# Hybrid attention and ConvFFN layer on eight cores: who reads the tail tokens' up-projection out of PSUM

## What was changed

ScalarE copies the AT chunk to an SBUF tile (two buffers) and that copy frees the PSUM bank. VectorE forms the same two weighted operations from the copy, and its second operation now signals the halo directly.

```diff
+        ATR = [T("ATR%d" % i, [128, 2, NT], F32) for i in range(2)]
...
 # ScalarE, linear(c)
+                elif kind == "AT":
+                    a.wait_ge(s_lf, c + 1)
+                    if x >= 2:
+                        a.wait_ge(s_ahalo, x - 1)
+                    a.copy(out=ATR[x % 2][:, :, :], in_=bank(b)[:, 0:2 * NT].rearrange("p (a t) -> p a t", a=2)).then_inc(e, 1)
...
 # VectorE, linear(c)
                 elif kind == "AT":
-                    v.wait_ge(s_lf, c + 1)
-                    at = bank(b)[:, 0:2 * NT].rearrange("p (a t) -> p a t", a=2)
+                    at = ATR[x % 2][:, :, :]
+                    v.wait_ge(s_le[c % 2], c // 2 + 1)
                     v.tensor_scalar(out=AHALO[:, x, :, :], in0=at, scalar1=FLAG[:, 0:1], scalar2=None, op0=ALU.mult).then_inc(s_ah1, 1)
                     v.wait_ge(s_ah1, x + 1)
                     v.scalar_tensor_tensor(out=AHALO[:, x, :, 2:NT], in0=at[:, :, 0:NT - 2], scalar=FLAG[:, 1:2], in1=AHALO[:, x, :, 2:NT],
-                                           op0=ALU.mult, op1=ALU.add).then_inc(e, 1)
-                    v.wait_ge(e, c // 2 + 1)
-                    v.sem_inc(s_ahalo, 1)
+                                           op0=ALU.mult, op1=ALU.add).then_inc(s_ahalo, 1)
```

## What the kernel has to compute

```python
x = x + jnp.concatenate([out_a, out_b], axis=-1) @ w_out[l]      # spatial gating heads, forgetting attention heads
x = x + conv_ffn(rms_norm(x, norm_ffn_g[l]), w_up[l], w_conv[l], b_conv[l], w_down[l])

def conv_ffn(h, w_up, w_conv, b_conv, w_down):
    a = h @ w_up                                                  # 1024 -> 2 * 2816
    a = causal_depthwise_conv(a, w_conv, width=3) + b_conv        # reads two positions before each
    g, val = jnp.split(a, 2, axis=-1)
    return (jax.nn.silu(g) * val) @ w_down
```

## Baseline

| | |
|---|---|
| time, median of 3 runs (lowest to highest) | 2950.51 us (2891.87 to 2960.29) |
| profiled execution, its own time | 2887.5 us |
| its span on the slowest core (all cores) | 2885.7 us (2864.7 to 2885.7) |
| TensorE matmuls busy | 2392.2 us, 83% |
| VectorE busy | 1854.2 us, 64% |
| ScalarE busy | 1790.3 us, 62% |
| GpSimd busy | 634.1 us, 22% |
| chain that ended last | PE 47%, DVE 18%, issue 18%, ACT 10% |
| first AT readout to the last one | 866.1 to 1115.7 us |
| the two AT operations of VectorE | 22 each, medians 242 and 246 ns |

### Its profile

How to read it: one execution, slowest core, us unless ns; L and a number is a source line. 1 busy time by engine, 2 the same in 40 slices (tenths; PEclk the granted TensorE clock), 3 DMA queues, 4 the chain that set the end, 5 groups by cost and what they waited for, 6 DMA issues and landing times.

```text
span 2885.7 us, 66217 instructions; the slowest of 8 cores (2864.7 to 2885.7 us)
## 1 busy us (share of the span) xinstructions
PE 2392.2 (83%) x21326; PEld 1140.3 (40%) x21326; DVE 1854.2 (64%) x3449; ACT 1790.3 (62%) x2347; POOL 634.1 (22%) x650
## 2 busy tenths in 40 slices
PE   3788888883677778998999898999889899998876
PEld 1344444442433333443444444444444444444422
DVE  4666667661345555389459837955983795498594
ACT  3455555530365555777778777877887887786231
POOL 1000000000111111244224323422442443242110
PEclk9899999995678888999999999999999999999998
DMA  9776666627422322153225324432532443253220
GB/s 269 206 216 209 209 207 214 211 82 263 170 74 85 102 76 94 50 167 127 94 84 174 111 72 138 147 104 66 185 108 80 136 152 102 60 185 100 82 94 30
DMA packets 233837, 384.91 MB, mean 133 GB/s; under 512 B 18704, under 2 KB 181008, under 8 KB 230304
## 3 DMA queue, kind: packets, MB, share of 16 engines
q1 hardware_dynamic: 233216, 380.10, 42.1%
q10 hardware_dynamic: 288, 0.59, 0.1%
HBM read 319.15 MB, written 61.47 MB: 132 GB/s over the span
## 4 chain that ended last, share of the span: by engine, by line
PE 47%; DVE 18%; issue 18%; ACT 10%; SPq 3%; DMA 2%; DVEq 1%; ACTq 0%; POOL 0%; POOLq 0%; PEldq 0%
PE PS L1542 9%; PE PS L1532 8%; PE PS L1429 8%; PE PS L1449 7%; ACT PT L800 5%; PE PS L1490 4%; PE PS L1278 4%; DVE Y L1116 3%; DVE Y L1111 3%; PE PS L1273 3%; ACT MASKH L790 1%; DMA KH<-ksc 1%; DVE Y L1105 1%; ACT DUMP L591 1%; PE PS L1258 1%
## 5 line engine op out<-in xcount | busy, mean ns | idle before, releaser
L800 ACT ACTIVATE PT<-PS 128x1024 bf16<-128x1024 f32 (+3 forms) x1152 | 1077.8, 986 | 376.6 <-PE PS L1429 308.2
L1532 PE MATMUL PS<-HT,WR 128*128 128x512 bf16 x2816 | 760.4, 395 | 108.6 <-DVE AHALO L1150 55.5
L1220 POOL TENSOR_TENSOR VP<-VR,WG 128x520 bf16<-128x520 bf16 x288 | 410.4, 1425 | 1468.9 <-PE PS L1449 781.4
L1449 PEld LDWEIGHTS PS<-VP,PT 128*128 128x128 bf16 x8832 | 396.1, 100 | 374.2 <-issue 258.4
L1449 PE MATMUL PS<-VP,PT 128*128 128x65 bf16 x8832 | 478.8, 198 | 15.3 <-DVE OB L1051 15.3
L1429 PE MATMUL PS<-QR,KR 64*128 64x512 bf16 (+2 forms) x2304 | 368.9, 389 | 94.8 <-ACT PT L800 91.9
L1235 POOL COPY AG<-AHALO 128x2 f32<-128x2 f32 x352 | 218.5, 626 | 660.1 <-DVE Y L1116 313.3
L1532 PEld LDWEIGHTS PS<-HT,WR 128*128 128x128 bf16 x2816 | 235.2, 100 | 314.8 <-issue 154.0
L1542 PE MATMUL PS<-WD,ACTT 128*128 128x512 bf16 x1408 | 352.1, 380 | 8.1 <-DVE ACTT L1093 6.6
L1033 DVE TENSOR_TENSOR VP<-VR,WG 128x520 bf16<-128x520 bf16 x288 | 210.0, 731 | 201.4 <-PE PS L1449 194.4
L1273 PE MATMUL PS<-WIN,HTA 128*128 128x512 bf16 (+1 forms) x1600 | 272.7, 324 | 14.1 <-ACT HTA L612 14.1
(11 more groups left out here) (160 smaller groups left out, 1909.3 us busy)
## 6 DMA issues: line engine op xcount, KB each, us to landing
WR<-wusc SPq DMA_DIRECT2D x176, 512.0 KB, 3.7
VR<-vsc SPq DMA_DIRECT2D x288, 130.0 KB, 3.1
KR<-ksc SPq DMA_DIRECT2D x288, 128.0 KB, 3.2
XA<-x SPq DMA_DIRECT2D x15, 2048.0 KB, 12.9
WST<-w_up SPq DMA_DIRECT2D x44, 512.0 KB, 6.6
WR<-wosc SPq DMA_DIRECT2D x16, 1024.0 KB, 5.4
X<-x SPq DMA_DIRECT2D x8, 2048.0 KB, 8.9
out<-X SPq DMA_DIRECT2D x32, 512.0 KB, 5.9
```

The costliest lines, as they stand in the source:

```text
L800: a.activation(out=PT[s % NPT][:, :, d * 128:512], in_=sc[:, :, d * 128:512], func=AF.Exp).then_inc(s_exp, 1)
L1220: p.tensor_tensor(out=VP[1][n % NPR][:, :].rearrange("p (b c) -> p b c", b=8), in0=VR[n % NVR][:, :].rearrange("p (b c) -> p b c", b=8), i ...
L1449: r = pe.matmul(PSUM[:, o:o + 65], lhsT=PT[s % NPT][:, e, q * 128:(q + 1) * 128], rhs=VP[q // 2][n % NPR][:, (kb % 4) * VW + 65 * e:(kb % ...
L1532: r = pe.matmul(b, lhsT=WR[:, q % 4, k * 256 + y * 128:k * 256 + (y + 1) * 128], rhs=HT[:, k, :], start=(k == 0), stop=(k == 7))
```

## Forecast, written ahead of the run

A loop of TensorE, VectorE and ScalarE waits was taken to bind the first segment's up-projection. Terms 54 + 19 - 18 = 55 us off the profiled 2887.5 us gave 2834 us, range 2812 to 2878.

## On the chip

The edit saved 2.6% of the run time.

The changed kernel is faster: the ratio of its time to the time before is 0.9742, 95% interval 0.9723 to 0.9762, so 2.6%. Its median is 2814.81 us (2813.87 to 2949.84, 4 runs). Medians here can include disturbed runs, in which some cores ran at a lower clock, and which the ratios leave out.

The account below looks back on a forecast made before the run.

Parts of the forecast that it names:

- TensorE's wait for VectorE, about 54 us, goes: First segment's up-projection: ScalarE's copy frees the bank early, so TensorE's 54.2 us of waiting in 20 waits disappear.
- The clock gains 19 us: First segment's up-projection: without the waits the granted clock rises from 0.85 to 0.95, shrinking 181.73 us busy by 19.
- New waits of TensorE for ScalarE take back 18 us: Same stretch: the short AT gives the preceding chunk's copy little time, so TensorE's 10.8 us of copy waits grow; 18 us taken.
- The stretch then runs in about 195 us, as a later up-projection stretch does: The first segment's 352 up-projection matmuls, 866 to 1116 us before, were to run in about 195 us.
- VectorE stays within a pair of TensorE: First segment's up-projection: with the bank freed early VectorE lags at most a pair; four AG buffers give that room.
- Later segments keep the gain: After the first segment: the time gained there stays gained, TensorE being first on the chain.
- The strongest other way: ScalarE reaches the AT copy behind two exponentials; 22 pairs trade equal waits, time stays about 2890 us; no separate chance given.

## Looking back

### Why the prediction was right, and where its sum was too small

The prediction was 2834 us in a range of 2812 to 2878; the kernel took 2814 us, 2.6% less. That is only 2 us inside the lower end of the range, and the outcome held likeliest, a change within 2% (0.51, against 0.45 for faster by over 2%), did not come. The direction and the mechanism held, the gain was undersized: about 55 us were forecast, the spans differ by 73.4 us (2885.7 to 2812.3). (2887.5 less the sum of 55 is 2832.5 us; the 2834 named is 1.5 us above it.)

The main cause: VectorE freed the PSUM bank of the tail tokens' chunk only after the last tap of the pair before, and TensorE's second chunk of each pair needed that bank. This closed a loop over three engines (TensorE's chunk, ScalarE's copy and tanh, VectorE's gate and taps, VectorE's release), so a pair took 11.6 us (242.7 / 21). With the bank freed early it takes 7.8 us (164.7 / 21), and TensorE is busy 147.64 of 164.80 us. With the release put back behind the taps, and ScalarE's copy and the new hand-over kept, the time was 1.0045 of before and the stretch 242.8 us in its profile. With VectorE reading the chunk itself but ahead of its taps, the time was 0.9779 of before. So the place of the release is what pays, and neither ScalarE nor the SBUF operand is needed for it.

Point by point, the steps in short form:

- "TensorE's wait for VectorE, about 54 us, goes": right. 54.2 us before, none after; 53.1 us again with the release put back.
- "The clock gains 19 us": right in kind, too small for the core it was read from, whose matmul time fell by 29.7 us. I had scaled the busy time by the mean clock, 181.73 us from 0.85 to 0.95, as if the low clock lay evenly over busy and idle time. It did not. (The clock came to 0.97; with it the same scaling gives 21.9 us, 177.36 x (1 - 0.85/0.97).) Busy times around one wait in the kernel before (the wait is the first row, the columns are span, PE, PEld, DVE, ACT, POOL, then the granted clock):

```profile
972.50:974.87 2.37, 0.04 (x2) 0.03 (x1) 2.12 (x5) 1.61 (x3) 0.00 (x0) 0.80 0.94 348
974.87:980.20 5.33, 5.33 (x31) 2.27 (x32) 0.70 (x1) 1.58 (x2) 1.79 (x3) 0.50 0.72 282
980.20:984.90 4.70, 4.46 (x56) 2.34 (x54) 2.55 (x5) 2.14 (x5) 1.05 (x1) 0.94 0.38 130
```

  The 5.33 us behind the wait run at 0.50, that is 1.2 of 2.4 GHz, and TensorE is busy in all of them. So the loss is reckoned better as (1 - clock) times the stretch: 0.15 x 242.7 - 0.03 x 164.8 = 31.5 us, near the 29.7 measured. On core 2 of both kernels, whose clock before was 0.89 in a stretch of 232.0 us, this gives 20.6 us, and the matmul time fell by 20.5 (168.14 to 147.64). That is near the 19 forecast, but by luck: the scaling would have given 13.9 us there. Filling the wait with matmuls whose results are thrown away shows that this clock costs time of itself: with the release still late, 12 added matmuls a pair made the whole kernel 0.81% faster than without them (23 us) and held the clock at 0.97. The Trainium skill, "TensorE: Matmul & The Clock Gate", Part 1, says that the default state is throttled and activity releases the throttle. The trace agrees: the clock was 0.80 over the 2.37 us in which TensorE was all but idle, 0.50 over the 5.33 busy us behind them and 0.94 over the next 4.70.
- "New waits of TensorE for ScalarE take back 18 us": the term that was most off. The waits for the copies, which it was about, grew by 2.9 us (9.0 to 11.9); with those for the exponentials (1.8 to 4.7) it is 5.8 us. The short AT chunk leaves the copy before it little time, as I had argued, but it did so before the change too: 13 such waits before, 14 after, the longest 1.5 us in both.
- With the measured sizes the sum is 54.2 + 29.7 - 5.8 = 78 us, which is the stretch's 77.9. (The agreement proves no cause: less busy time and less waiting of one engine must add up to the shorter stretch.) Of that 73.4 us reach the end, since the part ahead of the stretch was 4.7 us longer in the profiled execution (870.1 against 865.4 us, on another core); why is open.
- "The stretch then runs in about 195 us, as a later up-projection stretch does": wrong, it took 165. The later stretch, 200 us with TensorE busy for 180.39, holds the same 352 up-projection matmuls but more attention. It told that TensorE can be kept 90% busy, which held (147.64 of 164.80), and not how long this stretch would take.
- "VectorE stays within a pair of TensorE": right. No wait of ScalarE for a free buffer of its copy is in the trace.
- "Later segments keep the gain": right, 1777.6 and 1777.4 us behind the last tail chunk.
- The strongest other way, ScalarE reaching the copy behind two exponentials and TensorE waiting for it just as long: the delay came, the wait did not. In the pair looked at the copy stood behind two exponentials (from 944.07 us) and ended at 946.08, but TensorE still had two matmuls of the pair's first chunk to do from 946.94, before the chunk that needs the bank. No wait of TensorE for this copy is in the trace. VectorE waited for the copy once, 4.9 us at the first pair.

How the gain in the stretch divides by the runs: from the changed kernel with the late release put back (239.2 to 242.9 us on the eight cores, clock 0.85 or 0.86) to the same with 12 matmuls in each wait (218.7 to 221.7) it is the clock, some 22 us, net of what the added matmuls may have held up; with 6, which left TensorE 27.3 us of waiting for VectorE, it took 221.2 to 222.3. From there to the early release (164.5 to 164.8) it is the loop itself, some 55 us. The 29.7 us of cheaper matmuls are counted over the whole stretch, on and off the loop, so they need not be the 22; which of them lay on it I did not take apart.

### What to carry to other kernels

When two banks are used in turn, a bank's release belongs to the reader that reaches it first, or ahead of the long work of the reader that has it; a tiny readout behind 3 us of taps can hold the whole TensorE. Look for a loop: if engine A waits for B, and B then for C, and C for A, each in about every round, one link moved can free all three, as here. And where TensorE waits regularly in the middle of a stretch, add to the wait the loss that the granted clock shows, (1 - clock) times the stretch, if the low clock lies on busy time; here it came within 2 us on the two cores compared. Look at more than the slowest core: its clock can be lower than that of the rest.

### What the runs showed of the hardware

Short waits were enough to bring TensorE down to 1.2 GHz behind them (0.50 of its clock over the 5.33 busy us behind a wait of 2.33 us). In the kernel before, 20 waits with a mean of 2.7 us (54.2 / 20) and a longest of 3.5 us went with a clock of 0.85 over the stretch on the slowest core, and of 0.87 to 0.89 on the other seven. With the release late and six matmuls put into each wait, the waits left had a mean of 1.4 us (27.3 / 20), and the clock was 0.96. A kernel with 120 or 240 useless matmuls in the stretch was faster than the one without (0.9974 and 0.9964 of before, against 1.0045).
